# Halo chunks of a decoder block: the norm's weights multiplied in on GpSimd, the token's scale on VectorE

## The diff under test

For halo chunks GpSimd multiplies the x tile in place by the row of norm weights, in f32, once ScalarE's sum of squares has read the tile. VectorE then multiplies by the token's scale alone and writes the bf16 tile. Own chunks stay as they were. The list for `take_turns` gets the new operation `xg` and a smaller size for the halo's `hb`.

```diff
@@ chunk
         self.op("rd", "P", 1.6, 0.05, (("rms", n + 1),))
-        self.op("hb", "V", 1.32, 0.1, (("rd", n + 1), ("tp", n + 1 - NHB), ("gc", 1)), slot=slot)
+        if halo:
+            self.op("xg", "P", 2.65, 0.02, (("rms", n + 1), ("gc", 1)), slot=slot, after=n)
+        self.op("hb", "V", 0.87 if halo else 1.32, 0.1, (("rd", n + 1), ("tp", n + 1 - NHB), ("gc", 1), ("xg", n + 1 - NCH)),
+                slot=slot, halo=halo)
@@
-ON_POOL = ("ln", "gm", "mt", "rd", "va")
+ON_POOL = ("ln", "gm", "mt", "rd", "va", "xg")
@@ pool_program
+            elif kind == "xg":
+                q.wait_ge(S["g_in"], 16)
+                q.wait_ge(S["p0_ssq"], one.after + 2)
+                gp.tensor_tensor(self.xt[one.slot][:], self.xt[one.slot][:], self.gbc[:], ALU.mult).then_inc(S["xg_ok"], 1)
@@ vector_program
-                ve.scalar_tensor_tensor(self.hb[i % NHB][:], self.xt[one.slot][:], self.st[i % NST][:, 2:3], self.gbc[:],
-                                        ALU.mult, ALU.mult).then_inc(S["hb_ok"], 1)
+                if one.halo:
+                    q.wait_ge(S["xg_ok"], i + 1 - NCH)
+                    ve.tensor_scalar(self.hb[i % NHB][:], self.xt[one.slot][:], self.st[i % NST][:, 2:3], None, ALU.mult).then_inc(
+                        S["hb_ok"], 1)
+                else:
+                    ve.scalar_tensor_tensor(self.hb[i % NHB][:], self.xt[one.slot][:], self.st[i % NST][:, 2:3], self.gbc[:],
+                                            ALU.mult, ALU.mult).then_inc(S["hb_ok"], 1)
```

More of the change, by code:

```diff
@@ L562 @@
 COMPUTE_SEMS = (
-    "p0_ssq", "p0_ln", "p0_rstd", "hb_ok", "tp_mm", "hT_ok",
+    "p0_ssq", "p0_ln", "p0_rstd", "hb_ok", "xg_ok", "tp_mm", "hT_ok",
     "qk_mm", "sq_ok", "ss_mm", "ln_ok", "rs_ok", "qk_ok",
```

## The program it belongs to

```python
def _rmsnorm(t, g):
    t32 = t.astype(jnp.float32)
    t32 = t32 * lax.rsqrt(jnp.mean(t32 * t32, axis=-1, keepdims=True) + EPS)
    return (t32 * g.astype(jnp.float32)).astype(t.dtype)

def reference(x, norm_g, w_in, ...):
    h = _rmsnorm(x, norm_g[l])                        # x: 4 x 4096 x 1024, f32
    proj = jnp.einsum('bsd,dn->bsn', h, w_in[l])      # 1024 -> 10240 columns
    ...
    # branch A: gated spatial mixing within chunks of 128 tokens
    # branch B: windowed attention, windows 128, 512, 2048 with dilation 1, 4, 16
    # both are gated, projected, merged, projected once more and added to x
```

## Where the time went without the edit

| what | value |
|---|---|
| median of 3 runs | 971.57 us (968.83 to 1131.72) |
| profiled execution, its own time | 969.54 us |
| its span on the slowest core | 968.1 us |
| PE busy | 924.7 us (96%) |
| DVE busy | 638.0 us (66%) |
| ACT busy | 494.7 us (51%) |
| POOL busy | 177.4 us (18%) |
| PE's share of the chain that ended last | 89% |

### One profiled run, no edit

The page is one execution under the profiler, slowest core; times in us unless marked ns, Lnnn a source line. Parts: engine busy times, 40 slices in busy tenths (PEclk is TensorE's granted clock), DMA queues, the critical chain, the costliest instruction groups (busy, mean ns, idle before and its releaser), DMA issues.

```text
span 968.1 us, 20627 instructions; the slowest of 8 cores (963.4 to 968.1 us)
## 1 busy us (share of the span) xinstructions
PE 924.7 (96%) x7264; PEld 523.6 (54%) x7264; DVE 638.0 (66%) x925; ACT 494.7 (51%) x867; POOL 177.4 (18%) x242
## 2 busy tenths in 40 slices
PE   2789999999999999999999999899999999999898
PEld 1446656765666756566656684454444444444343
DVE  4768986579675688666797688887778533333243
ACT  4568866557575576766576747443333322222000
POOL 5432300000000000000001000013444434333100
PEclk9799999999999999999999999999999999999999
DMA  9984402212321213122119121011212495542297
GB/s 252 256 223 113 111 13 42 48 36 41 58 45 35 45 24 66 23 56 45 27 30 143 32 37 33 1 36 31 43 27 36 80 201 101 109 85 62 65 296 269
DMA packets 34178, 79.32 MB, mean 82 GB/s; under 512 B 3744, under 2 KB 4896, under 8 KB 34080
## 3 DMA queue, kind: packets, MB, share of 16 engines
q0 software_dynamic: 15072, 26.61, 19.1%
q1 hardware_dynamic: 16560, 43.00, 13.6%
q10 hardware_dynamic: 2448, 8.40, 3.2%
HBM read 87.83 MB, written 16.78 MB: 108 GB/s over the span
## 4 chain that ended last, share of the span: by engine, by line
PE 89%; DMA 3%; DVE 2%; ACT 2%; issue 2%; POOL 1%; SPq 0%; ACTq 0%; DVEq 0%; POOLq 0%
PE pb L871 21%; PE pb L977 14%; PE pb L889 13%; PE pb L963 11%; PE pb L925 8%; PE pb L985 6%; PE pb L916 5%; PE pb L944 4%; PE pb L901 3%; PE pb L877 2%; DMA xt<-xo 1%; PE pb L862 1%; DMA xt<-xh 1%; DVE hb L1104 1%; PE pb L954 1%
## 5 line engine op out<-in xcount | busy, mean ns | idle before, releaser
L871 PE MATMUL pb<-hTo,wr 128*128 128x512 bf16 x768 | 186.8, 387 | 4.3 <-DMA wr<-w_in 2.4
L1013 ACT ACTIVATE sq<-pb 128x512 bf16<-128x512 f32 (+1 forms) x120 | 70.2, 585 | 120.2 <-PE pb L871 119.7
L871 PEld LDWEIGHTS pb<-hTo,wr 128*128 128x128 bf16 x768 | 71.4, 99 | 81.9 <-issue 10.0
L783 POOL DMA_DIRECT2D wr<-w_in x68 | 37.4, 551 | 419.2 <-PE pb L871 241.1
L1029 ACT ACTIVATE E<-pb 128x512 bf16<-128x512 f32 x192 | 103.0, 590 | 21.2 <-PE pb L901 21.0
L963 PE MATMUL pb<-hTo,wr 128*128 128x512 bf16 x512 | 110.8, 379 | 0.0
L889 PE MATMUL pb<-wr,hTo 128*128 128x128 bf16 x1536 | 107.4, 221 | 0.9 <-ACT E L1029 0.8
L889 PEld LDWEIGHTS pb<-wr,hTo 128*128 128x128 bf16 x1536 | 97.8, 120 | 5.6 <-issue 1.7
L1119 DVE SCALAR_TENSOR_TENSOR kT<-pb,cf,lr 128x512 bf16<-128x512 f32 (+1 forms) x72 | 70.9, 985 | 43.2 <-ACT lr L1021 42.6
L1019 ACT ACTIVATE lr<-pb,cf 128x512 f32<-128x512 f32 (+1 forms) x120 | 81.2, 677 | 12.3 <-PE pb L877 11.7
L1154 DVE TENSOR_TENSOR acc<-pb,acc 128x512 f32<-128x512 f32 x64 | 70.8, 1108 | 22.7 <-PE pb L916 22.3
(11 more groups left out here) (86 smaller groups left out, 1369.7 us busy)
## 6 DMA issues: line engine op xcount, KB each, us to landing
wr<-w_in POOLq DMA_DIRECT2D x68, 256.0 KB, 5.4
xt<-xo SPq DMA_DIRECT2D x16, 512.0 KB, 8.1
xt<-xh SPq DMA_DIRECT2D x16, 512.0 KB, 5.3
gates<-gs SPq DMA_DIRECT2D x32, 256.0 KB, 2.9
gl<-gates SPq DMA_DIRECT2D x32, 256.0 KB, 3.1
xf<-xo ACTq DMA_DIRECT2D x16, 512.0 KB, 6.3
out<-ot SPq DMA_DIRECT2D x16, 512.0 KB, 5.9
Wv<-w_in POOLq DMA_DIRECT2D x2, 1024.0 KB, 16.5
```

The costliest lines, as they stand in the source:

```text
L871: ins = tn.matmul(ps[:, 0:one.n], w[:, kc, :], src[:, kc, one.t0:one.t0 + one.n], start=(kc == 0), stop=(kc == 7))
```

## Forecast, written ahead of the run

TensorE was taken to set the end, working 48.4 of 50 us from 75 to 125 us. VectorE's net 8 to 16 us more, partly absorbed, carried 3 to 6 us: about 970 us to 974 us, range 966 to 984.

## On the chip

The kernel now needs 1.1% more time.

The changed kernel is slower. It takes 980.53 us (median of 4 runs, 979.23 to 981.98); the kernel before takes 970.21 us in the runs beside it. The medians differ by 10.3 us. The ratio is 1.0113, with a 95% interval of 1.0098 to 1.0127; it compares fast runs alone and leaves out one run of the kernel before that fell into a slower state (1131.72 us).

A forecast was written before the change was run, and what follows sets the result against it.

The forecast's parts named there:

- That a VectorE operation over SBUF waits for GpSimd's product: hb multiplications and attention masks: each new GpSimd product holds VectorE up for 1 to 1.5 us.
- What VectorE pays and saves: Halo chunks' hb and attention masks: VectorE pays 16 to 24 us, saves 7.6, so 8 to 16 us more.
- What of that reaches the end: VectorE's added time against slack and TensorE's projections: 3 to 6 us carried to the kernel's end.
- VectorE's slack: VectorE's idle time from 75 to 125 us: 3.6 us, set against its 8 to 16 us more.
- The longer way of a chunk: Each halo chunk, sum of squares to transposes: waits 2.6 us longer, less what the reciprocal root hides.
- The other side: VectorE's new form and masks seldom meet GpSimd's product: 7.6 us kept, TensorE's gaps close, about 968 us.

## Review

### Why the prediction was right in its direction and range, and too low

The forecast was 974 us in a range of 966 to 984, 3 to 6 us more than before; the kernel took 980.53 us, 10.3 more. The main cause of the loss is that VectorE's operations on SBUF are held up while GpSimd's product runs. With products that nothing depends on, the kernel took 976.57 us, against 969.21 us without any product (both leave the norm's weights out of the halo); the changed kernel took 980.53 and the kernel before 970.21.

- **That a VectorE operation over SBUF waits for GpSimd's product: right.** It was inferred from a late stage of the kernel before, where a 0.74 us operation took 1.76 us under a product and ended 0.55 us behind it. In the changed kernel an hb took 2.75 us instead of 0.74, also ending 0.55 us after the product. The Trainium skill, "SBUF — State Buffer", section "SBUF: two separate sides", says that VectorE and GpSimd share one pair of ports, locked for a whole instruction, and that the other side blocks fully rather than sharing bandwidth. The trace agrees: the lengthened operations end 0.55 to 0.63 us after the product, and those that read PSUM (0.68 us for the copy) do not lengthen.
- **What VectorE pays and saves: right.** The prediction had 16 to 24 us paid against 7.6 saved, 8 to 16 us net. Measured from 50 to 150 us: hb 24.4 us, where the old form cost 16 × 1.276 = 20.4 and the unhindered new one 16 × 0.744 = 11.9; masks 15.3 us instead of 10.4. That is 12.5 + 4.9 = 17.4 us paid and 8.5 saved, 8.9 net. The price of GpSimd's product (estimated 2.6 us, measured 2.36) and that of the new hb (0.80 and 0.74) were close.
- **What of that reaches the end: mis-sized, and the step that failed.** The prediction took 3.6 us of VectorE's slack off the net cost, assumed that TensorE would go on with projections during part of the rest, and carried 3 to 6 us. The measured difference is 10.3 us, 8.0 of them between the first attention scores and the first output gate: nearly the whole net cost of 8.9 us, and no slack to take off. TensorE's order is fixed, so the transposes behind a held hb and the products behind a held mask make it stand still: it waits 5.5 us for held hb, up to 2.8 us at a time, and 1.1 us for held masks, and idles 9.8 of 75 us from 75 to 150 us, where it idled 2.1 before. VectorE's slack, an average over 50 us, did not help an operation that TensorE was waiting for at that moment.
- **The longer way of a chunk: named, but not carried as a term; the result bears that out, by luck.** The prediction hoped that the root would hide part of the 2.6 us. Root and product stand in one queue, so the root hides nothing: from the sum of squares to the end of the root 4.1 us pass in one chunk and 6.3 us in another. It cost nothing all the same, because VectorE came later still: on none of the eight cores was it idle before a halo hb between 50 and 150 us. That is a matter of the order of work. With the same arithmetic in the order of the kernel before, VectorE waited 7.5 to 9.6 us for GpSimd's roots. The prediction did not look at this.
- **The clock: not foreseen, and a small part of the loss.** On all eight cores the granted clock falls in one or two of the 25 us windows between 100 and 150 us, to as low as 0.88. On the slowest core it is 0.69 from 125 to 135 us, between the two levels of 1.2 and 2.4 GHz on average, after TensorE had worked only 20.3 of the 25 us before. In the kernel before it is 1.00 there on all cores. The loss does not need it: with the products that nothing depends on, six cores kept a clock of 1.00 from 75 to 175 us and took 135.0 to 135.6 us from the first scores to the first output gate, against 127.5 without the product; the two whose clock fell to 0.93 and 0.94 took 136.7 and 136.8 us.
- **The changed order of work: no cause.** The old arithmetic in the new order took 971.86 us, the new arithmetic in the old order 981.29 us.
- **The other side (the saving is kept, about 968 us): not met.** It would have needed the two engines to miss each other. Without the product the kernel took 969.21 us, so even then 0.2% was the most to be had.

From the first scores to the first output gate the product costs 11.35 us, measured against the same kernel without it. 8.0 of them came back with products that nothing depends on. What stays open is the other 3.4 us: they fit the longer product of the changed kernel (2.36 us for 1.89) and the clock, but neither was tried by itself. The 2.3 us of the loss outside this part of the kernel were not followed.

### What to carry to other kernels

Before moving part of a VectorE operation to GpSimd, look in the trace for VectorE operations that overlap a GpSimd product, and compare their longest with their median time. If the longest is the median plus most of the product, then work moved to GpSimd is added to VectorE's wait, and also to that of its neighbours which the change leaves alone (here the masks, +4.9 us). Where a fixed order makes TensorE wait for each result at once, count the whole delay of the held operation; here average slack was no cushion. And before a wait is blamed, look at the idle time ahead of the operation that should have waited: here it was 0.0 us, which told a held operation from a late one.

### What the runs showed of the hardware that was not expected

- The hold goes both ways. In the run whose products nothing depends on, one product that met two hb and two masks took 3.79 us, where its median is 1.89:

```profile
87.50 1.45 DVE L1121 TENSOR_SCALAR hb<-xt,st 128x1024 bf16<-128x1024 f32 x2
87.58 3.79 POOL L784 TENSOR_TENSOR scr<-gbc 128x1024 f32<-128x1024 f32 x1
88.82 0.79 DVE L1156 TENSOR_TENSOR E<-E,cbf 128x512 bf16<-128x512 bf16 x2
```

- GpSimd's product of a tile with itself into another tile, 128x1024 f32, takes 1.89 us at the median; that of two different tiles, in place, of the same shape takes 2.36 us. Inputs and output differ at once, so which of them makes the difference is not shown.
